# Output projection by column halves, earlier expert loads, and the first expert pair's rows as products with 0/1 marks in a two-layer mixer and expert kernel

## Chip, core and metric

The kernel runs on one core of a Trainium2 chip. The metric is the device time of one execution in microseconds, in the median of several runs.

## What is computed

512 tokens of 1024 features pass two layers. Each layer mixes tokens (layer 0 by latent attention, layer 1 by pooling over windows; both also attend to a memory of 256 rows), applies an output projection to the concatenated mix, and adds a hierarchical mixture of 32 experts. Cut to what matters here:

```python
x = x + jnp.concatenate([mix, xa], axis=-1) @ w_o[i]
h = rmsnorm(x, g_ffn[i])
lg = h @ w_rg + b_rg                 # 4 groups: the best one is taken
le = h @ w_re + b_re                 # 32 experts: the best two within the group
...
for e in range(32):                  # comb: weights of the two experts, else 0
    a = silu(h @ w_gate[e]) * (h @ w_up[e])
    y = y + comb[:, e:e + 1] * (a @ w_down[e])
x = x + y
```

All matrices are fp32; an expert has three of 1 MB (gate and up 1024 x 256, down 256 x 1024), so the experts of a layer are 100.7 MB.

## The kernel before, in words

Tokens lie in four tiles (NT) of 128, features in eight slices (KD) of 128. Each engine runs a program of its own; semaphores order them, and each engine and each DMA queue works in the order in which its program is written. SyncE's queue carries all plain transfers, GpSimd's queue the indirect ones.

**Output projection** (TensorE L1489 to L1532). The mix and the matrix are each split into a high and a low part; a 128 x 512 block of the result is a chain of 24 products (8 slices by high-high, high-low, low-high). The blocks run tile by tile, column half 0 and then 1 within each tile. Every finished block counts `o_full`. VectorE adds it to X (`residual`, L997 to L1027, `o_added`), ScalarE forms the sum of squares (L654), VectorE the normalised row (`xn`, L1023) in `rows2`. TensorE turns a tile's rows (`turn_rows`, L1491) behind the next tile's first block and forms the router's logits (`logits`, L1501) behind its second; the last tile's come behind the last chain. The high parts of the matrix lie in the buffer WIN, the low parts in WE, both of which later hold expert weights.

**Router.** VectorE picks group and experts in a chain of small operations (L1029 to L1075). TensorE counts with 0/1 products how many earlier tokens chose the same expert (`ranks`, L1534 to L1541). From ranks VectorE forms one-hot rows (`RO`, L1085), with which TensorE forms, per pair of experts, a table of 2 x 64 slots: which token sits there (L1548, read into GIDX at L1091) and where its result goes (L1555, read into SIDX at L1099).

**Experts** (`experts`, TensorE L1559 to L1633). 16 pairs. For pair i, GpSimd gathers 128 rows from `xn_dram` by GIDX (L547), TensorE turns them (`rows_T`, L1590), ScalarE and VectorE copy a half each to XGT (L825, L1140), then gate and up products (L1572), silu on ScalarE (L832), product with up on VectorE (L1145), `hidden_T`, down products (L1585), copies to YS (L846, L1152), and a scatter by SIDX to `y_dram` (L556). On TensorE pair i+1's rows are turned between pair i's up products and its hidden transposes. When a pair has more than 64 tokens for an expert, extra rounds run; there are none with these inputs.

**Weights** (SyncE L326 to L376). A ring of three slots holds three pairs. Pair 0 is loaded when the mix is done. SyncE then writes the normalised rows to DRAM as they appear (L352), waits for the last `o_full`, and issues pair 1 and pair 2. After that the refill for pair i waits for pair i-3's up products (`gu_full`) before gate and up, and for its down products (`y_full`) before down:

```python
for i in range(RING, PAIRS):
    sp.wait_ge(sem("gu_full"), PAIRS * l + i - RING + 1)
    load(l, i, 0)
    load(l, i, 1)
    sp.wait_ge(sem("y_full"), PAIRS * l + i - RING + 1)
    load(l, i, 2)
```

A `load` is two transfers of 1 MB, one for each expert. Slot 2 is WIN and XN, slots 0 and 1 are halves of WE; layer 1 begins with slot 1.

## Time and profile before

| | us |
|---|---|
| runs: median (lowest to highest of 3) | 970.08 (966.94 to 972.19) |
| the profiled execution | 968.95 |
| its span, first to last instruction | 967.1 |
| busy in the span: TensorE 79%, VectorE 32%, ScalarE 25%, GpSimd 14% | 767.3, 305.1, 241.7, 139.8 |
| bytes moved: 258.80 MB, mean 268 GB/s | |

The span has 1.85 us around it that no instruction fills. Layer 0's mixing lasts to about 195 us, its output projection to 245, its router to 260, its experts to about 508; layer 1's projection runs from 625 to 675, its experts end at about 937. PE stands for TensorE, DVE for VectorE, ACT for ScalarE, POOL for GpSimd, SP for SyncE; a "q" behind it is the engine's queue of transfers. Times in rows are microseconds from the start of the span.

### The profile page before, as it was taken

The page shows a single profiled execution, that of the slowest core. Times are in us where ns is not written, and L with a number is a line of the kernel's source. Part 1 is how long each engine was busy: PE and PEld are TensorE (multiplying, and loading weights), DVE is VectorE, ACT ScalarE, POOL GpSimd, SP SyncE. Part 2 cuts the span into 40 slices and gives each one's busy share as a digit, 9 for nine tenths or more (in the row PEclk, how much of TensorE's full clock was granted, in tenths as well). Part 3 has the DMA queues.
Part 4 walks back from the last instruction along what each step waited for, and adds up shares of the span by engine and source line. Part 5 has one row for each costly group of instructions (what it writes and reads, how often), then busy time and mean ns, then how long its engine had stood idle before and what let it go on. Part 6 is the DMA issues. An engine that isn't in the chain of part 4 may idle for free. (4 is left out here: it accounts for less than half of the span.)

```text
span 967.1 us, 11732 instructions
## 1 busy us (share of the span) xinstructions
PE 767.3 (79%) x4756; PEld 502.2 (52%) x4756; DVE 305.1 (32%) x593; ACT 241.7 (25%) x532; POOL 139.8 (14%) x168
## 2 busy tenths in 40 slices
PE   5998989799489998778770898899299997777750
PEld 3676455488355554454430687488255554444420
DVE  4146777823511110101017804522511111111106
ACT  4244666511111110101015404411111111111102
POOL 4010011300211111010005400200201110100000
PEclk9999999999689999999995899999599999999995
DMA  9700000071899999999987200251999999999926
GB/s 332 275 1 1 0 1 1 1 304 44 325 406 415 418 421 419 421 418 422 421 359 297 86 1 1 78 232 47 416 414 420 420 419 420 419 420 421 415 114 258
DMA packets 51256, 258.80 MB, mean 268 GB/s; under 512 B 14048, under 2 KB 15104, under 8 KB 26112
## 3 DMA queue, kind: packets, MB, share of 16 engines
q1 hardware_dynamic: 41728, 241.18, 60.9%
q0 software_dynamic: 9472, 16.84, 4.8%
q8 instruction: 40, 0.66, 0.3%
q14 instruction: 16, 0.13, 0.0%
HBM read 251.56 MB, written 23.20 MB: 284 GB/s over the span
## 5 line engine op out<-in xcount | busy, mean ns | idle before, releaser
L1572 PE MATMUL bank<-WE,T 128*64 128x256 f32 x1408 | 162.7, 387 | 27.9 <-DMA WE<-in_w_expert_up_dram 14.1
L1572 PEld LDWEIGHTS bank<-WE,T 128*64 128x64 f32 x1408 | 106.2, 139 | 90.9 <-issue 31.1
L1145 DVE TENSOR_TENSOR T<-bank,T 128x256 f32<-128x256 f32 x32 | 13.6, 425 | 270.5 <-ACT T L832 270.5
L1585 PE MATMUL bank<-WE,T 128*64 128x512 f32 x352 | 80.4, 598 | 17.0 <-ACT T L839 15.5
L556 POOL DMA_INDIRECT expert_rows<-T,SIDX x32 | 32.0, 1001 | 412.3 <-DVE T L1152 412.3
L1572 PE MATMUL bank<-WIN,T 128*64 128x256 f32 x640 | 75.7, 393 | 15.6 <-DMA WIN<-in_w_expert_gate_dram 10.1
L832 ACT ACTIVATE T<-bank 128x256 f32<-128x256 f32 x32 | 12.3, 383 | 259.5 <-PE bank L1572 259.5
L1572 PEld LDWEIGHTS bank<-WIN,T 128*64 128x64 f32 x640 | 49.6, 141 | 45.3 <-issue 17.5
L1152 DVE COPY T<-bank 128x512 f32<-128x512 f32 x32 | 22.1, 692 | 136.8 <-PE bank L1585 136.8
L1585 PEld LDWEIGHTS bank<-WE,T 128*64 128x64 f32 x352 | 25.6, 136 | 56.6 <-issue 37.5
L846 ACT ACTIVATE T<-bank 128x512 f32<-128x512 f32 x32 | 19.1, 597 | 133.4 <-PE bank L1585 133.4
L1566 PE MATMUL bank<-ident,HT 128*128 128x128 f32 x256 | 38.7, 296 | 17.2 <-DMA HT<-xn_rows,GIDX 17.2
L1463 PE MATMUL bank<-ident,XN 128*128 128x128 f32 x80 | 18.6, 392 | 41.0 <-DVE XN L953 31.1
L1523 PE MATMUL bank<-w_out_lo,mixed_hi 128*128 128x512 f32 x128 | 49.9, 390 | 0.0
L1566 PEld LDWEIGHTS bank<-ident,HT 128*128 128x128 f32 x256 | 32.2, 195 | 29.0 <-DMA HT<-xn_rows,GIDX 17.4
L1585 PE MATMUL bank<-XN,T 128*64 128x512 f32 x160 | 38.2, 621 | 9.8 <-issue 7.0
L1523 PE MATMUL bank<-weights_hi,mixed_hi 128*128 128x512 f32 x96 | 38.5, 401 | 0.9 <-POOL w_out_lo L608 0.9
L1463 PEld LDWEIGHTS bank<-ident,XN 128*128 128x128 f32 x80 | 14.3, 209 | 45.8 <-DVE XN L953 33.8
L1484 PE MATMUL bank<-WIN,HT 128*128 128x416 f32 (+1 forms) x128 | 36.3, 446 | 0.0
L547 POOL DMA_INDIRECT HT<-xn_rows,GIDX x32 | 32.6, 1020 | 24.0 <-PE bank L1566 12.1
L1779 PE MATMUL bank<-T,WE 96*128 96x512 f32 (+3 forms) x96 | 32.0, 454 | 0.0
L511 POOL TENSOR_TENSOR w_out_lo<-WE,weights_hi 128x1024 fp32r<-128x1024 f32 x8 | 19.2, 2405 | 82.0 <-ACT weights_hi L692 82.0
(283 smaller groups left out, 1191.1 us busy)
## 6 DMA issues: line engine op xcount, KB each, us to landing
WE<-in_w_expert_gate_dram SPq DMA_DIRECT2D x44, 1024.0 KB, 23.0
WE<-in_w_expert_up_dram SPq DMA_DIRECT2D x44, 1024.0 KB, 23.9
WE<-in_w_expert_down_dram SPq DMA_DIRECT2D x44, 1024.0 KB, 24.5
WIN<-in_w_expert_gate_dram SPq DMA_DIRECT2D x20, 1024.0 KB, 24.4
WIN<-in_w_expert_up_dram SPq DMA_DIRECT2D x20, 1024.0 KB, 24.6
XN<-in_w_expert_down_dram SPq DMA_DIRECT2D x20, 1024.0 KB, 27.6
WE<-in_w_o_dram SPq DMA_DIRECT2D x2, 4096.0 KB, 26.6
xn_rows<-HT SPq DMA_DIRECT2D x8, 512.0 KB, 2.6
```

What stands on the lines that cost most here:

```text
L511: pool.tensor_tensor(OUT_LO[0][:, k, :], w_out[0][:, k, :], W_HI[:, k, :].bitcast(F32), ALU.subtract)\
L547: pool.indirect_dma_start(out=XG[:, b, :], out_offset=None, in_=xn_dram[l], in_offset=bass.IndirectOffsetOnAxis(ap=GIDX[:, i:i + 1], axis= ...
L556: pool.indirect_dma_start(out=y_dram[l], out_offset=bass.IndirectOffsetOnAxis(ap=SIDX[:, i:i + 1], axis=0), in_=YS[:, b, :], in_offset=Non ...
L846: act.activation(YS[:, i % 2, 0:D // 2], bank(6), ACT.Copy).then_inc(sem("ys_act"), 1)
L1152: dve.tensor_copy(YS[:, i % 2, D // 2:], bank(7)).then_inc(sem("ys_dve"), 1)
L1463: ins = pe.transpose(bank(turn_bank(int(n == 3), k))[:, t * P:(t + 1) * P], XN[:, t, k:D:KD], ident[:, :])
L1484: ins = pe.matmul(bank(banks_of(t, j))[:, 0:b - a], tokens[:, k, t * P:(t + 1) * P], w[:, k, a:b], start=(k == 0 and m == 0), stop=(k == K ...
L1523: ins = pe.matmul(bank(2 + n % 4), a[:, k, t * P:(t + 1) * P], w[:, j * 512:(j + 1) * 512], start=(i == 0 and m == 0), stop=(i == KD - 1 a ...
L1566: yield pe.transpose(bank(k // 4)[:, (k % 4) * P:(k % 4 + 1) * P], XG[:, b, k:D:KD], ident[:, :])
L1572: ins = pe.matmul(out_[half(e), :], XGT[:, b, k, half(e)], units[e][:, k * FE:(k + 1) * FE], start=(k == 0), stop=(k == KD - 1))
L1585: ins = pe.matmul(bank(6 + j)[half(e), :], AT[:, k, half(e)], units[e][:, k * D + j * 512:k * D + (j + 1) * 512], start=(k == 0), stop=(k ...
L1779: pe.matmul(bank(b)[:, at:at + width], qT[e][0:QKD, t * P:(t + 1) * P], kT[e][0:QKD, 0:width], start=True, stop=False)
```

## The change

The output matrix is kept, split and loaded as two column halves (`load_out`, `out_hi`, `split_out`), and the projection runs column half 0 for all four tiles, then half 1; the turning of a tile's rows stands in the middle of the next tile's second chain. At half 0's end SyncE issues expert matrices into the regions that this frees: in layer 0 pair 1's up and pair 2's gate, in layer 1 pair 1's gate and down; layer 1 issues pair 2's gate even before. The rest follows behind the last `o_full` as before. In the ring's refill gate now waits for the earlier pair's gate products alone (`gate_full`), up for its up products.

Pair 0 has no gather any more. VectorE forms RM (rank, or a value that matches nothing where the token isn't the expert's) and from it FIRST, a 0/1 mark for each token and each of the 128 slots of pair 0. TensorE multiplies `rows2`, still in SBUF, with these marks: 8 column sets by 4 tiles, 32 fp32 products of 128 x 128 on 128 columns, which give pair 0's rows already turned. They stand ahead of the slot table's products; the gathers of pairs 1 to 3 come behind them. The table for the scatter (L1555) moves behind pair 0's up products (`router_rows`), and VectorE's reading of it to the end of its router.

```diff
-        w_out = [view(WEflat, at, KD, D) for at in OUT_AT]
+        w_out = [view(WEflat, at, 2, KD, D // 2) for at in OUT_AT]
         W_HI = over("WIN", 0, "weights_hi", [P, KD, D], F32R)
+        OUT_HI0 = over("WIN", 0, "w_out_hi_0", [P, 2, KD, D // 2], F32R)
         POOL_LO = over("WE", 2 * RB, "w_pool_lo", [P, KD, D], F32R)
-        OUT_LO = [over("WE", at, f"w_out_lo_{l}", [P, KD, D], F32R) for l, at in enumerate(OUT_AT)]
+        OUT_LO = [over("WE", at, f"w_out_lo_{l}", [P, 2, KD, D // 2], F32R) for l, at in enumerate(OUT_AT)]
         TOK_HI = over("HT", 0, "tokens_hi", [P, KD, S], F32R)
         TOK_LO = over("T", 0, "tokens_lo", [P, KD, S], F32R)
         MIX_HI = over("XN", 0, "mixed_hi", [P, KD, S], F32R)
...
-        POS = view(T, 896, NT, E)
+        POS = view(T, 2816, NT, E)
+        RM = view(T, 2784, NT, PAIR)
+        FIRST = view(T, 3072, NT, P)
         PM = view(T, 1600, 2 * NT, E)
...
-        def out_hi(l, k):
-
-            return OUT_HI[:, k, :] if l == 1 and k < KD // 2 else W_HI[:, k, :]
+        def out_hi(l, j):
+
+            return OUT_HI1[:, :, :] if l == 1 and j == 0 else OUT_HI0[:, j, :, :]
+
+        def load_out(sp, l):
+            for j in range(2):
+                sp.dma_start(w_out[l][:, j], w_o[l][:, j * 512:(j + 1) * 512].rearrange("(k p) n -> p k n", p=P))\
+                    .then_inc(sem("w_out_in"), 16)
...
+                if l == 1:
+                    load(l, 2, 0)
+                sp.wait_ge(sem("o_full"), 2 * NT * l + NT)
+                if l == 0:
+                    load(l, 1, 1)
+                    load(l, 2, 0)
+                else:
+                    load(l, 1, 0)
+                    load(l, 1, 2)
+
                 def rows(t):
...
-                load(l, 1, 0)
+                load(l, 1, 0 if l == 0 else 1)
                 rows(NT - 1)
-                load(l, 1, 1)
-                load(l, 1, 2)
-                for kind in range(3):
-                    load(l, 2, kind)
+                if l == 0:
+                    load(l, 1, 2)
+                load(l, 2, 1)
+                load(l, 2, 2)
                 if l == 1:
                     sp.wait_ge(sem("router_full"), NT * 2)
                     sp.dma_start(gfin, row(g_final).to_broadcast([P, D])).then_inc(sem("gfin_in"), 16)
                 for i in range(RING, PAIRS):
+                    sp.wait_ge(sem("gate_full"), PAIRS * l + i - RING + 1)
+                    load(l, i, 0)
                     sp.wait_ge(sem("gu_full"), PAIRS * l + i - RING + 1)
-                    load(l, i, 0)
                     load(l, i, 1)
                     sp.wait_ge(sem("y_full"), PAIRS * l + i - RING + 1)
...
                 pool.wait_ge(sem("xn_out"), 16 * NT * (l + 1))
+
+                pool.wait_ge(sem("xt_full"), 2 * PAIRS * l + 2)
...
-                for i in range(4):
+                for i in range(1, 4):
                     gather(i)
...
-                eng.wait_ge(sem("o_added"), 2 * NT * (n // 2 - 1) + 2 * t + 2)
+                eng.wait_ge(sem("o_added"), 2 * NT * (n // 2 - 1) + NT + t + 1)
...
-            def split(m, k, w):
-
-                if m == 1:
-                    act.wait_ge(sem("w_pool_in"), 16)
+            def split(k):
+
+                act.wait_ge(sem("w_pool_in"), 16)
+                act.activation(W_HI[:, k, :], w_pool[:, k, :], ACT.Copy).then_inc(sem("w_hi"), 1)
+
+            def split_out(l, n):
+
+                act.wait_ge(sem("w_out_in"), 32 * (l + 1))
+                if l == 0:
+                    act.activation(OUT_HI0[:, :, n, :], w_out[0][:, :, n, :], ACT.Copy).then_inc(sem("w_hi"), 1)
                 else:
-                    act.wait_ge(sem("w_out_in"), 16 * (m // 2 + 1))
-                act.activation(out_hi(m // 2, k), w[:, k, :], ACT.Copy).then_inc(sem("w_hi"), 1)
+                    j, k = n // 4, slice(2 * (n % 4), 2 * (n % 4) + 2)
+                    act.activation(out_hi(1, j)[:, k, :], w_out[1][:, j, k, :], ACT.Copy).then_inc(sem("w_hi"), 1)
             def mem_exp(l, h, tiles=range(NT)):
...
+                    if i == 1:
+
+                        act.wait_ge(sem("slot_pos_ready"), l + 1)
                     act.wait_ge(sem("xt_full"), 2 * g + 1)
...
+
+                def added(j, t):
+                    dve.wait_ge(sem("o_full"), 2 * NT * l + NT * j + t + 1)
+                    part = X[:, t, j * 512:(j + 1) * 512]
+                    dve.tensor_tensor(part, bank(2 + t), part, ALU.add).then_inc(sem("o_added"), 1)
+
                 for t in range(NT):
-                    for j in range(2):
-                        dve.wait_ge(sem("o_full"), 2 * NT * l + 2 * t + j + 1)
-                        part = X[:, t, j * 512:(j + 1) * 512]
-                        dve.tensor_tensor(part, bank(2 + (2 * t + j) % 4), part, ALU.add).then_inc(sem("o_added"), 1)
+                    added(0, t)
+                for t in range(NT):
+                    added(1, t)
...
                 dve.wait_ge(sem("chosen"), l + 1)
+                link(dve.scalar_tensor_tensor(out=RM, in0=AB[:, :, 0:PAIR], scalar=-float(S), in1=bank(7, NT, E)[:, :, 0:PAIR],
+                                              op0=ALU.mult, op1=ALU.add))
+                s = iota_s[:, :].rearrange("p (a e s) -> p a e s", a=1, e=PAIR).to_broadcast([P, NT, PAIR, SLOTS])
+                r = RM.rearrange("p t (e a) -> p t e a", a=1).to_broadcast([P, NT, PAIR, SLOTS])
+                dve.scalar_tensor_tensor(out=FIRST.rearrange("p t (e s) -> p t e s", e=PAIR), in0=s, scalar=-float(S), in1=r,
+                                         op0=ALU.add, op1=ALU.is_equal).then_inc(sem("first_marks"), 1)
                 ranks = bank(7)[:, 0:NT * E].rearrange("p (a n) -> p a n", a=1)
...
+                dve.wait_ge(sem("xt_full"), 2 * PAIRS * l + 2)
+                dve.tensor_copy(XGT[:, 0, 4:8, :], bank(1, 4, P)).then_inc(sem("xgt_dve"), 1)
+
                 dve.wait_ge(sem("table_full"), 2 * l + 1)
                 for b in range(PAIR):
                     rows = slice(b * SLOTS, (b + 1) * SLOTS)
...
+                dve.wait_ge(sem("table_full"), 2 * l + 2)
+                if l == 0:
+
+                    dve.wait_ge(sem("slot_cleared"), 16 * 2)
+                for b in range(PAIR):
+                    rows = slice(b * SLOTS, (b + 1) * SLOTS)
+                    ins = dve.tensor_scalar(SIDX[rows, 0:PAIRS], bank(5)[rows, b:E:PAIR], float(NO_TOKEN), None, ALU.add)
+                link(ins)
+
             def tokens_of(a, b, done, count):
...
-                rows_turned(0)
                 for i in range(PAIRS):
...
-                    pe.wait_ge(sem("o_added"), 2 * (NT * l + t) + 2)
+                    pe.wait_ge(sem("o_added"), 2 * NT * l + NT + t + 1)
...
-                for t in range(NT):
-                    for j in range(2):
-                        n = 2 * t + j
-                        if n >= 4:
-                            pe.wait_ge(sem("o_added"), 2 * NT * l + n - 3)
+                for j in range(2):
+                    for t in range(NT):
+                        if j == 1:
+                            pe.wait_ge(sem("o_added"), 2 * NT * l + t + 1)
                         for i, k in enumerate(MIX_ORDER[l]):
-                            if n == 0:
+                            if j == 0 and t == 0:
                                 pe.wait_ge(sem("tok_lo"), 2 * KD * l + i + 1)
-
-                            high = out_hi(l, k)
-                            for m, (a, w) in enumerate(((MIX_HI, high), (MIX_HI, OUT_LO[l][:, k, :]), (MIX_LO[l], high))):
-                                ins = pe.matmul(bank(2 + n % 4), a[:, k, t * P:(t + 1) * P],
-                                                w[:, j * 512:(j + 1) * 512], start=(i == 0 and m == 0),
+                            if j == 1 and t >= 1 and i == KD // 2:
+                                turn_rows(t - 1)
+
+                            high, low = out_hi(l, j)[:, k, :], OUT_LO[l][:, j, k, :]
+                            for m, (a, w) in enumerate(((MIX_HI, high), (MIX_HI, low), (MIX_LO[l], high))):
+                                ins = pe.matmul(bank(2 + t), a[:, k, t * P:(t + 1) * P], w, start=(i == 0 and m == 0),
                                                 stop=(i == KD - 1 and m == 2))
                         ins.then_inc(sem("o_full"), 1)
-                        if j == 0 and t >= 1:
-                            turn_rows(t - 1)
                         if j == 1 and t >= 1:
                             logits(t - 1)
...
+
+                pe.wait_ge(sem("first_marks"), l + 1)
+                pe.wait_ge(sem("xT_act"), NT * (l + 1))
+                pe.wait_ge(sem("xT_dve"), NT * (l + 1))
+                for t in range(NT):
+                    pe.wait_ge(sem("xn"), TILES[2 * l + 2] + t + 1)
+                for k in range(KD):
+                    for t in range(NT):
+                        ins = pe.matmul(bank(k // 4)[:, (k % 4) * P:(k % 4 + 1) * P], rows2[:, t, k:D:KD], FIRST[:, t, :],
+                                        start=(t == 0), stop=(t == NT - 1))
+                    if k % 4 == 3:
+                        ins.then_inc(sem("xt_full"), 1)
                 pe.wait_ge(sem("slot_values"), 3 * l + 2)
...
+            def router_rows(l):
+
                 pe.wait_ge(sem("slot_values"), 3 * l + 3)
...
-                    pe.wait_ge(sem(f"xg_in_{i % 4}"), 16 * (g // 4 + 1))
+                    pe.wait_ge(sem(f"xg_in_{i % 4}"), 16 * (3 * l + i // 4 if i % 4 == 0 else g // 4 + 1))
...
-                    gate_or_up(i % 2, bank(2 + i % 2)[:, 0:FE], RINGS[slot][0:2])
+                    gate_or_up(i % 2, bank(2 + i % 2)[:, 0:FE], RINGS[slot][0:2]).then_inc(sem("gate_full"), 1)
                     pe.wait_ge(sem(f"up_in_{slot}"), 16 * PAIR * (lap_of(l, i) + 1))
                     gate_or_up(i % 2, bank(2 + i % 2)[:, FE:], RINGS[slot][2:4]).then_inc(sem("gu_full"), 1)
...
-                rows_T(0)
                 for i in range(PAIRS):
                     gate_up(i)
+                    if i == 0:
+                        router_rows(l)
                     if i + 1 < PAIRS:
```

## Rows read from the trace of the kernel before

**Rows 1.** The page's 40 slices of 24.2 us: busy tenths of the DMA engines.
```profile
DMA  9700000071899999999987200251999999999926
```

**Rows 2.** Two windows: busy time by engine, granted clock, DMA share, GB/s.
```profile
core 0: us, PE busy (x) PEld busy (x) DVE busy (x) ACT busy (x) POOL busy (x), PEclk, DMA share, GB/s
200.00:210.00 10.00, 10.00 (x45) 8.29 (x45) 1.70 (x4) 2.63 (x4) 0.00 (x0) 1.00 1.02 427
300.00:400.00 100.00, 88.92 (x654) 51.77 (x652) 12.66 (x21) 13.73 (x28) 16.22 (x16) 0.98 1.02 420
```

**Rows 3.** Timeline of ScalarE in layer 0's experts: start, duration, line, operation, idle before.
```profile
280.52 0.39 ACT L832 ACTIVATE T<-bank 128x256 f32<-128x256 f32 x1 [8.73 <-PE bank L1572]
...
286.09 0.60 ACT L846 ACTIVATE T<-bank 128x512 f32<-128x512 f32 x1 [3.75 <-PE bank L1585]
...
355.40 0.38 ACT L832 ACTIVATE T<-bank 128x256 f32<-128x256 f32 x1 [6.31 <-PE bank L1572]
...
368.63 0.38 ACT L832 ACTIVATE T<-bank 128x256 f32<-128x256 f32 x1 [7.06 <-PE bank L1572]
...
500.31 0.38 ACT L832 ACTIVATE T<-bank 128x256 f32<-128x256 f32 x1 [9.17 <-PE bank L1572]
```

**Rows 4.** The page's DMA queues: packets, MB, share; this one carries gathers and scatters.
```profile
q0 software_dynamic: 9472, 16.84, 4.8%
```

**Rows 5.** Timeline of SyncE: start and duration of each group of issues.
```profile
195.64 0.91 SPq L331 DMA_DIRECT2D WE<-in_w_expert_gate_dram  x2
...
245.44 0.81 SPq L331 DMA_DIRECT2D WE<-in_w_expert_gate_dram  x2
...
255.03 0.93 SPq L331 DMA_DIRECT2D XN<-in_w_expert_down_dram  x2
280.51 0.80 SPq L331 DMA_DIRECT2D WE<-in_w_expert_gate_dram  x2
...
517.41 0.45 SPq L408 DMA_DIRECT2D WE<-in_w_o_dram  x1
...
674.98 0.81 SPq L331 DMA_DIRECT2D WE<-in_w_expert_gate_dram  x2
```

**Rows 6.** Windows of 1 us, columns as in rows 2.
```profile
247.00:248.00 1.00, 1.00 (x10) 0.88 (x9) 0.34 (x3) 0.78 (x4) 0.00 (x0) 1.00 0.74 287
...
274.00:275.00 1.00, 1.00 (x7) 0.56 (x5) 0.00 (x0) 0.00 (x0) 0.00 (x0) 0.50 0.99 406
275.00:276.00 1.00, 1.00 (x12) 0.70 (x9) 0.00 (x0) 0.00 (x0) 0.00 (x0) 0.91 1.07 422
```

**Rows 7.** Timeline of TensorE: last ranks, first pair, one transpose alone, layer 1's ranks.
```profile
255.78 0.27 PE L1539 MATMUL bank<-T,onesb 128*128 128x32 bf16 x4
...
268.74 1.97 PE L1566 MATMUL bank<-ident,HT 128*128 128x128 f32 x8 [8.64 <-DMA HT<-xn_rows,GIDX]
271.61 8.87 PE L1572 MATMUL bank<-WE,T 128*64 128x256 f32 x64 [0.90 <-issue]
...
530.46 0.48 PE L1463 MATMUL bank<-ident,XN 128*128 128x128 f32 x1 [3.31 <-DVE XN L953]
...
685.31 0.27 PE L1539 MATMUL bank<-T,onesb 128*128 128x32 bf16 x4
```

**Rows 8.** Timeline of VectorE: the one-hot rows and the copy of pair 0's second half.
```profile
257.00 1.71 DVE L1085 TENSOR_TENSOR T<-iota_s,T 128x512 bf16<-128x512 f32 x2
...
270.81 0.69 DVE L1140 COPY T<-bank 128x512 f32<-128x512 f32 x1 [7.71 <-PE bank L1566]
```

**Rows 9.** Groups by line and form: records, busy us, mean ns of one; two fp32 products.
```profile
L1484 PE MATMUL bank<-WIN,HT 128*128 128x416 f32 x64 | 23.0, 512 | 0.0
...
L1507 PE MATMUL bank<-WR,T 128*128 128x36 f32 x64 | 7.5, 275 | 0.3 <-ACT T L662 0.3
```

**Rows 10.** Timeline of GpSimd: the issue of the first gather of layer 0.
```profile
259.87 1.16 POOL L547 DMA_INDIRECT HT<-xn_rows,GIDX  x1 [1.71 <-DVE GIDX L1091]
```

**Rows 11.** The output matrix of layer 1: time from issue to landing; its first reader.
```profile
WE<-in_w_o_dram SPq DMA_DIRECT2D x1, 4096.0 KB, 19.8
...
542.51 3.90 ACT L692 ACTIVATE w_out_hi<-WE 128x1024 fp32r<-128x1024 f32 x4
```

More of the change, by code:

```diff
@@ L153, in program @@
         MIX_LO = [over("WE", 2 * RB, "mixed_lo", [P, KD, S], F32R), TOK_LO]
-        OUT_HI = over("WE", KD * D, "w_out_hi", [P, KD // 2, D], F32R)
+        OUT_HI1 = over("WE", KD * D, "w_out_hi_1", [P, KD, D // 2], F32R)
         w_mla = view(WIN, 0, KD, ZW)
@@ L312, in _ @@
             sp.dma_start(w_q.rearrange("p k n -> p (k n)"), feat(w_uq[0])).then_inc(sem("w_qkv_in"), 16)
-            sp.dma_start(w_out[0], w_o[0].rearrange("(k p) n -> p k n", p=P)).then_inc(sem("w_out_in"), 16)
+            load_out(sp, 0)
             for l in range(2):
@@ L407, in _ @@
                     sp.wait_ge(sem("gu_full"), PAIRS)
-                    sp.dma_start(w_out[1], w_o[1].rearrange("(k p) n -> p k n", p=P)).then_inc(sem("w_out_in"), 16)
+                    load_out(sp, 1)
                     sp.wait_ge(sem("y_full"), PAIRS - 2)
@@ L510, in _ @@
                 pool.wait_ge(sem("w_hi"), k + 1)
-                pool.tensor_tensor(OUT_LO[0][:, k, :], w_out[0][:, k, :], W_HI[:, k, :].bitcast(F32), ALU.subtract)\
-                    .then_inc(sem("w_lo"), 1)
+                pool.tensor_tensor(OUT_LO[0][:, :, k, :], w_out[0][:, :, k, :], OUT_HI0[:, :, k, :].bitcast(F32),
+                                   ALU.subtract).then_inc(sem("w_lo"), 1)
             def band_matrices():
@@ L605, in _ @@
                     band_matrices()
-                    for k in range(KD):
-                        pool.wait_ge(sem("w_hi"), 2 * KD + k + 1)
-                        pool.tensor_tensor(OUT_LO[1][:, k, :], w_out[1][:, k, :], out_hi(1, k).bitcast(F32), ALU.subtract)\
-                            .then_inc(sem("w_out_lo"), 1)
+                    for n in range(KD):
+                        j, k = n // 4, slice(2 * (n % 4), 2 * (n % 4) + 2)
+                        pool.wait_ge(sem("w_hi"), 2 * KD + n + 1)
+                        pool.tensor_tensor(OUT_LO[1][:, j, k, :], w_out[1][:, j, k, :], out_hi(1, j)[:, k, :].bitcast(F32),
+                                           ALU.subtract).then_inc(sem("w_out_lo"), 1)
         def turn_bank(m, k):
@@ L684, in turned @@
                     act.activation(TOK_HI[:, k, :], bank(turn_bank(m, k)), ACT.Copy, scale=g).then_inc(sem("tok_hi"), 1)
-            def split(m, k, w):
-                if m == 1:
-                    act.wait_ge(sem("w_pool_in"), 16)
-                else:
-                    act.wait_ge(sem("w_out_in"), 16 * (m // 2 + 1))
-                act.activation(out_hi(m // 2, k), w[:, k, :], ACT.Copy).then_inc(sem("w_hi"), 1)
+            def split(k):
[5 more added lines that the diff above has]
+                    act.activation(OUT_HI0[:, :, n, :], w_out[0][:, :, n, :], ACT.Copy).then_inc(sem("w_hi"), 1)
+                else:
+                    j, k = n // 4, slice(2 * (n % 4), 2 * (n % 4) + 2)
+                    act.activation(out_hi(1, j)[:, k, :], w_out[1][:, j, k, :], ACT.Copy).then_inc(sem("w_hi"), 1)
             def mem_exp(l, h, tiles=range(NT)):
@@ L806, in _ @@
                 for k in SPLITS[m]:
-                    split(0, k, w_out[0])
+                    split_out(0, k)
                 head_exp(2 * m + 1)
@@ L881, in _ @@
             for k in range(KD):
-                split(1, k, w_pool)
+                split(k)
             norm_squares(3)
@@ L885, in _ @@
             for k in range(KD // 2):
-                split(2, k, w_out[1])
+                split_out(1, k)
             for t in range(NT):
@@ L898, in _ @@
             act.wait_ge(sem("zp_full"), 2 * NT)
-            split(2, 4, w_out[1])
+            split_out(1, 4)
             mem_exp(1, 0, (0, 1))
@@ L909, in _ @@
             windows(6)
-            split(2, 5, w_out[1])
+            split_out(1, 5)
             mix_hi(1, 0)
@@ L917, in _ @@
                 mix_hi(1, n)
-            split(2, 6, w_out[1])
-            split(2, 7, w_out[1])
+            split_out(1, 6)
+            split_out(1, 7)
             mem_turned(1, 2)
@@ L1092, in router @@
                         .then_inc(sem("gidx_ready"), 1)
-                dve.wait_ge(sem("table_full"), 2 * l + 2)
-                if l == 0:
-                    dve.wait_ge(sem("slot_cleared"), 16 * 2)
-                for b in range(PAIR):
-                    rows = slice(b * SLOTS, (b + 1) * SLOTS)
-                    ins = dve.tensor_scalar(SIDX[rows, 0:PAIRS], bank(5)[rows, b:E:PAIR], float(NO_TOKEN), None, ALU.add)
-                link(ins)
                 dve.wait_ge(sem("router_act"), 2 * l + 1)
```

## The prediction

> **What bounds the kernel now.** I read the slices of the span first [rows 1]: the DMA engines are full from about 245 to 500 us and again from 675 to 920, which are the two expert stages, and nearly idle in the stage ahead of each. The reader is to see both: full queues where the weights stream, empty ones just before. The windows come next [rows 2]: in 300 to 400 the 16 engines move 420 GB/s, the highest rate that lasts, with TensorE at 89%. The rows of ScalarE's silu, one per pair of experts, say which of the two limits [rows 3]. From pair 0 (280.52) to pair 6 (355.40) the pitch is 74.88 / 6 = 12.48 us, TensorE's own; from pair 7 (368.63) to pair 15 (500.31) it is 131.68 / 8 = 16.46 us. A pair needs 6.29 MB of weights and its gather and scatter, which at 0.263 MB each (16.84 MB over 64 transfers [rows 4]) make 6.82 MB, 16.2 us at 420 GB/s. So the last nine pairs wait for weights, and an expert stage ends when its stream of weights ends. SyncE's issues [rows 5] show where the stream starts: pair 1's gate matrices go out at 245.44, when the projection ends, the last prefetch at 255.03, and the first refill of the ring at 280.51, set by pair 0's gate and up products. Up to there about 14.4 MB were queued (pairs 1 and 2, one xn tile, five gathers), 34 us at 420 GB/s, so the queue was still busy until about 281.3 and the stream had no hole. Flow begins about 1.6 us after the issue: in 247 to 248 it is still 287 GB/s [rows 6].
>
> An expert stage is then worth as many microseconds as bytes leave the stretch behind the projection, less any hole that opens before the refill.
>
> **The change, part by part.** *Loads moved ahead.* In layer 0 pair 1's up and pair 2's gate matrices (4.19 MB, 10.0 us at 420) go out at half projection, in layer 1 pair 2's gate, pair 1's gate and down (6.29 MB, 15.0 us). The projection runs from pair 0's issue at 195.64 to 245.44 [rows 5], so its half comes near 220, and pair 0 (6.29 MB, 15 us) has landed by then. They run beside products only: in 200 to 210 TensorE is busy 10.00 of 10 us while 427 GB/s land [rows 2], so I charge nothing; if that cover failed, it would show as longer chains.
>
> *The gather that goes.* 0.26 MB less in each stream, 0.6 us. Relief: 10.6 us in layer 0 and 15.6 in layer 1.
>
> *The hole that opens.* Behind the projection layer 0 has only 8.9 MB left to prefetch (four matrix pairs, one xn tile): 245.44 + 1.6 + 21.2 = 268.2. Layer 1 has 7.34 MB (three matrix pairs, an xn tile, the final gain of 0.5 MB): 674.98 + 1.6 + 17.5 = 694.1. Then the queue waits for pair 0's gate products, which now release the gate refill by themselves. When do they end?
>
> The ranks end at 255.78 + 0.27 = 256.05 [rows 7]. The small marks operation costs 0.2 us with its step and the wide one, 512 elements, half of the one-hot row's 1.71 us [rows 8], so the products start at 257.3. There are 32 of them (8 column sets by 4 token tiles), fp32, 128 by 128 on 128 columns. No row has this operation. The nearest by shape is the transpose [rows 7], 8 records in 1.97 us at the low clock, one record each. The nearest by kind are ordinary fp32 products [rows 9]: the input projection has 32 products of 416 columns and 64 records in 23.0 us, so two records each and 0.72 us; the logits have 8 products, so 32 in a layer and 64 records, 7.5 us, 0.117 us a record although only 36 columns pass. I take the kind: two records of 0.117 us at 2.4 GHz, double at 1.2 GHz. 64 records are 7.5 us if all run at the high level and 15.0 if none does; these are the ends.
>
> The Trainium skill, "FP8 and Floating Point Precision", section TensorE Precision Notes, says that true FP32 takes four passes through the array. By that rule one product streams 4 x 128 columns, an estimate of 0.213 us at 2.4 GHz or 6.8 us for 32, against 3.7 us for 32 single records at 0.117; the input projection agrees with the rule (0.72 us is 4.15 cycles per column).
>
> Which clock? TensorE has waited for VectorE's router chain and starts at the low level. In the first pair now, transposes start at 268.74 and gate products at 271.61, and the granted clock goes from 0.50 in 274 to 275 to 0.91 in the next [rows 6, 7]: 6.3 us after the first, 3.5 after the second. I take the middle, 4.9 us: up to 262.2 there run 21 records at 0.234, then 43 at 0.117 to 267.2, and the last drains by 267.5. The copy of the second half (0.69 us [rows 8]; the gate followed 0.8 us behind its start before) puts the gate products at 268.4. Gate and up took 8.87 us from 271.61, 3.5 of them at half clock, so 7.1 at full; half of that, 3.5, ends the gate at 271.9. The refill, which waited for the up products too until now, flows from 273.5.
>
> Layer 1 is 429.53 us later at the ranks (685.31), so gate ends at 701.4 and the refill flows from 703.0.
>
> Holes: 273.5 - 268.2 = 5.3 us in layer 0; 703.0 - 694.1 = 8.9 in layer 1. The gathers of pairs 1 to 4 (1.05 MB, 2.5 us) go out from about 268.5, since the index table now stands behind the products, and land mostly in the hole; I count 2.0 us as filled, with ends of 0 and 2.5. Net gain: 10.6 - 3.3 = 7.3 us and 15.6 - 6.9 = 8.7 us, together 16.0.
>
> *The new wait for pair 1.* Its gather is issued near 268.6. The first gather took 8.87 us from issue (259.87) to transposes with full queues [rows 7, 10], which would be 277.5. The gate and up products of pair 0 end at 275.4, the eight products of the scatter table follow, so pair 1's transposes wait between 0 and 2 us. Behind them on TensorE stand pair 0's hidden transposes and down products, on SyncE the refill of the down matrices; but the gate and up refill keeps the queue busy until 283.5, and down products end 5.6 us after the up products (280.52 to 286.09 [rows 3]), at 281 to 283. Cost 0 to 1.5 us a layer; I take 0.
>
> *Parts at no cost.* The projection runs the same 192 products in column halves; the turned rows sit in the middle of a chain, 2.7 us before the logits need them, and behind the last chain the order is as it was. The splits keep their element counts and lie beside attention. The output matrix in two pieces has rows of 2 KB instead of 4: layer 1's was issued at 517.41, landed 19.8 us later at 537.2 and is first read at 542.51 [rows 11], so 5.3 us cover it; without them ScalarE's splits would move, not TensorE. The scatter table's reading and ScalarE's wait for the slot positions lie behind pair 0's gate products and ahead of pair 1's. TensorE's own pitch of 12.48 from an earlier start stays below the stream, so it does not become the bound: even from 275.4, 15 x 12.48 ends at 463, the stream at 493.
>
> **Sum.** The profiled execution took 968.95 us (span 967.1). 968.95 - 16.0 = 953. The median of the runs shown, 970.08, is 1.1 above it and would give 954.
>
> **The rivals.** *The products stay at the low clock.* If the clock rises only behind them, they take 15.0 us, end at 272.6, and gate products run at the low level too: 7.0 us, gate ends at 280.5, about where the first refill went out before. The holes grow by 8.6 us a layer, more than all the net gain: 16.0 - 17.2, some 970. With gate already at the high level it is 277, 10 us lost in all, 963. Taken together: 966. For it: every first pair now begins at 1.2 GHz. Against: the rise came 6.3 us after the first work, in less time than the products last. Chance 0.12, of which 0.03 is faster by over 0.5%.
>
> *Products at the transpose's price.* One record each, 32 in all: 4.9 us at the low level, 21 records, then 11 at 0.117, so they end at 263.8, 3.7 us sooner; 16.0 + 7.4 = 23.4, so 945. Against: both fp32 rows show two records. Chance 0.10.
>
> *Slower: the products do not overlap.* Four products add into the same 128 columns. If each record waited for the one before, and one alone lasts 0.48 us at the low clock (at 530.46 [rows 7]), 64 would take 31 us instead of 10, and the gate would end near 293. The holes grow by 21 us a layer: 968.95 - 16 + 42 = 995. It decides from the point where they eat the 16 us, 8 us a layer, so at 18 us for 32 products, 0.57 each. Against: in the input projection eight products add into one bank, and their records follow at 0.36 us though one lasts 0.51 [rows 9]. Chance 0.04.
>
> **How the numbers follow.** The forecast case has 0.74. Its own ends are the clock (products end 265.1 to 268.5, so plus 4.8 or minus 2), the fill of the hole (plus 1, minus 4) and pair 1's wait (minus 3): 947 to 962. With the transpose's price below, the range is 945 to 962, which leaves out the slow products and most of the low-clock case. A change of 0.5%, about 5 us, is what a measurement of this kernel can tell from none. Faster by more: 0.74 + 0.10 + 0.03 = 0.87; within: 0.09; slower: 0.04.
>
> **What would show it.** In the changed profile the 32 products start near 257 and last about 10 us in 64 records; the first silu comes near 275.5 instead of 280.5; DMA shows a hole of 3 to 5 us near 269 and 7 to 9 near 695, and the issues of up or gate matrices at half projection; pairs 7 to 15 keep their 16.5 us pitch and pair 15's silu stands at 493. Wrong would be: products past 273, a hole above 10 us, a second hole ahead of pair 0's down products, or a late pitch of 12.5, which would mean that weights are no longer the bound.

## The result, and the profile after the change

The changed kernel takes 965.42 us (median; 962.21 to 968.39) where the kernel before, on the same chip, takes 970.47 (966.52 to 972.60): a ratio of 0.9950, 95% interval 0.9939 to 0.9962. It is faster by 5 us. The forecast was 953.0 with a range of 945 to 962, so a gain of 16 us was expected and a third of it came.

The profiled execution of the changed kernel took 962.21 us (span 960.5), the lowest of its runs, so its trace shows a little more gain than the medians: 6.7 us against the 968.95 of the profile before. The slices of the page, DMA engines, 24 us each, stand against [rows 1]:

```profile
DMA  9800000075869999999997300284789999999926
```

Ahead of the first stream a slice that was 1 is now 5, ahead of the second 5 and 1 have become 8 and 4: those are the early loads. But behind them a 9 has become a 6, and in layer 1 two have become 7 and 8: there the queues now run dry. The issues of SyncE show the new order (start, duration, operation; compare [rows 5]):

```profile
216.74 0.80 SPq L339 DMA_DIRECT2D WE<-in_w_expert_up_dram  x2
217.59 1.03 SPq L339 DMA_DIRECT2D WIN<-in_w_expert_gate_dram  x2
244.93 0.81 SPq L339 DMA_DIRECT2D WE<-in_w_expert_gate_dram  x2
...
276.67 1.61 SPq L339 DMA_DIRECT2D WE<-in_w_expert_gate_dram  x2
280.13 1.29 SPq L339 DMA_DIRECT2D WE<-in_w_expert_up_dram  x2
```

Two matrix pairs go out at half projection, the projection itself ends where it did (244.93 against 245.44), and the first refill waits for the gate products alone. But it goes out 31.74 us behind the projection's end; before it was 35.07, forecast were 26.5. What lies between stands in TensorE's timeline (compare [rows 7]):

```profile
255.25 0.27 PE L1581 MATMUL bank<-T,onesb 128*128 128x32 bf16 x4
256.61 15.53 PE L1592 MATMUL bank<-T,HT 128*128 128x128 f32 x64 [1.09 <-DVE T L1119]
271.98 0.55 PE L1602 MATMUL bank<-T 128*128 128x32 bf16 x16
272.97 7.13 PE L1628 MATMUL bank<-WE,T 128*64 128x256 f32 x64 [0.44 <-issue]
280.03 0.36 PE L1611 MATMUL bank<-T 128*128 128x32 bf16 x8
280.24 1.14 PE L1622 MATMUL bank<-ident,HT 128*128 128x128 f32 x8
```

The products start as soon after the ranks as forecast (1.09 us behind the end of the last of them, forecast 1.25) and are 64 records, as forecast, but they last 15.5 us, not 10. Layer 1 repeats it: its 64 last 15.55 us from 681.54. The windows of 1 us (busy by engine, granted clock, DMA share, GB/s; compare [rows 6]) show what this does to the stream:

```profile
257.00:258.00 1.00, 1.00 (x6) 1.00 (x5) 0.97 (x2) 0.00 (x0) 0.94 (x2) 0.50 1.01 426
261.00:262.00 1.00, 1.00 (x6) 1.00 (x5) 0.00 (x0) 0.00 (x0) 0.00 (x0) 1.00 0.99 418
267.00:268.00 1.00, 1.00 (x6) 1.00 (x5) 0.00 (x0) 0.00 (x0) 0.00 (x0) 1.00 0.73 303
268.00:269.00 1.00, 1.00 (x6) 1.00 (x6) 0.00 (x0) 0.00 (x0) 0.00 (x0) 1.00 0.08 33
...
274.00:275.00 1.00, 1.00 (x14) 0.78 (x11) 0.90 (x5) 0.00 (x0) 0.70 (x2) 1.00 0.00 0
...
278.00:279.00 1.00, 1.00 (x12) 0.82 (x10) 0.00 (x0) 0.00 (x0) 0.47 (x1) 1.00 0.55 164
279.00:280.00 1.00, 1.00 (x11) 0.52 (x6) 0.00 (x0) 0.00 (x0) 0.00 (x0) 1.00 1.05 414
```

The prefetch ends at 267.7 (forecast 268.2), and then nothing flows until four gathers trickle in from 275 and the refill from 279: a hole of 11 us where 5.3 were forecast. In layer 1 it reaches from 689.2 to 704, 14.8 us where 8.9 were forecast; the prediction had named a hole above 10 us as a sign that it is wrong. One more thing stands in these rows: 257 to 258 has the granted clock at 0.50 and 261 to 262 at 1.00, yet both windows touch the same six records. TensorE's clock does not set this pace. Two short stretches of the timeline, one at each level, count the records:

```profile
256.61 3.00 PE L1592 MATMUL bank<-T,HT 128*128 128x128 f32 x11 [1.09 <-DVE T L1119]
...
260.78 7.54 PE L1592 MATMUL bank<-T,HT 128*128 128x128 f32 x31
```

That is 0.27 us each below and 0.24 above, with the end of the last one counted in; forecast were 0.234 and 0.117. At half the clock and at all of it the record takes nearly the same. A product has two operands: the stationary one, which TensorE takes in by an instruction of its own (LDWEIGHTS, a weight load), and the moving one. The group of these weight loads (minimum, median and maximum in ns) says that they are long as well, 336 against the 193 of the pairs' transposes on their line:

```profile
L1592 PEld LDWEIGHTS bank<-T,HT x128: 312/336/341, 256.6 to 696.6; 128*128 128x128 f32 x128
```

Where the stream ends is read from ScalarE's silu, of pair 7 and pair 15 in layer 0 and of pair 15 in layer 1 (compare [rows 3]):

```profile
367.82 0.39 ACT L863 ACTIVATE T<-bank 128x256 f32<-128x256 f32 x1 [6.31 <-PE bank L1628]
...
497.72 0.38 ACT L863 ACTIVATE T<-bank 128x256 f32<-128x256 f32 x1 [9.17 <-PE bank L1628]
...
922.78 0.38 ACT L863 ACTIVATE T<-bank 128x256 f32<-128x256 f32 x1 [9.07 <-PE bank L1628]
```

In the kernel before, layer 1's first load and its pair 15 stand here:

```profile
623.87 0.80 SPq L331 DMA_DIRECT2D WE<-in_w_expert_gate_dram  x2
...
930.57 0.38 ACT L832 ACTIVATE T<-bank 128x256 f32<-128x256 f32 x1 [9.07 <-PE bank L1572]
```

Pair 15 comes at 497.72 against 500.31, and in layer 1 at 922.78 against 930.57; layer 1's first load went out 5.1 us earlier (618.74 against 623.87). So each expert stage has gained 2.6 to 2.7 us and the stretch between them 2.5; at the end 1.2 are given back. The 2.5 of the stretch between can't be put down to the change: from pair 15's silu to layer 1's first load it is 123.56 us in the kernel before and 121.02 here, but also 120.91 in the control below, which has nothing of the change, and 123.52 in the first run below, which has all of it. It differs from execution to execution by about what was gained here. The gain of the change is then that of the two stages, 5.3 us (0.5 of it ahead of the first projection's end), close to the 5 of the medians.

### The profile page after: what moved, and what is told of

The parts are those of the page before. It is cut to its first block and busy times, and to the rows that moved or that the text cites. A ratio compares the mean times of both kernels' runs of the same rounds, so it can differ in the third digit from the quotient of the medians.

```text
span 960.5 us, 11966 instructions
## 1 busy us (share of the span) xinstructions
PE 782.9 (82%) x4868; PEld 524.6 (55%) x4868; DVE 307.2 (32%) x597; ACT 241.2 (25%) x532; POOL 138.5 (14%) x166
## 5 line engine op out<-in xcount | busy, mean ns | idle before, releaser
L1628 PE MATMUL bank<-WE,T 128*64 128x256 f32 x1408 | 158.5, 380 | 27.6 <-DMA WE<-in_w_expert_gate_dram 13.4
L1628 PE MATMUL bank<-WIN,T 128*64 128x256 f32 x640 | 72.4, 381 | 15.8 <-DMA WIN<-in_w_expert_gate_dram 7.9
L1628 PEld LDWEIGHTS bank<-WIN,T 128*64 128x64 f32 x640 | 47.5, 137 | 44.3 <-issue 15.3
L1641 PEld LDWEIGHTS bank<-WE,T 128*64 128x64 f32 x352 | 25.3, 136 | 55.2 <-issue 37.7
L1568 PE MATMUL bank<-w_out_hi,mixed_hi 128*128 128x512 f32 x128 | 51.0, 399 | 0.9 <-POOL w_out_lo L630 0.9
L1622 PEld LDWEIGHTS bank<-ident,HT 128*128 128x128 f32 x240 | 29.1, 194 | 10.8 <-issue 10.8
L1622 PE MATMUL bank<-ident,HT 128*128 128x128 f32 x240 | 34.7, 288 | 0.0
L1592 PE MATMUL bank<-T,HT 128*128 128x128 f32 x128 | 31.1, 414 | 2.2 <-DVE T L1119 2.2
```

The source lines that it names most:

```text
L1568: ins = pe.matmul(bank(2 + t), a[:, k, t * P:(t + 1) * P], w, start=(i == 0 and m == 0), stop=(i == KD - 1 and m == 2))
L1592: ins = pe.matmul(bank(k // 4)[:, (k % 4) * P:(k % 4 + 1) * P], rows2[:, t, k:D:KD], FIRST[:, t, :], start=(t == 0), stop=(t == NT - 1))
L1622: yield pe.transpose(bank(k // 4)[:, (k % 4) * P:(k % 4 + 1) * P], XG[:, b, k:D:KD], ident[:, :])
L1628: ins = pe.matmul(out_[half(e), :], XGT[:, b, k, half(e)], units[e][:, k * FE:(k + 1) * FE], start=(k == 0), stop=(k == KD - 1))
L1641: ins = pe.matmul(bank(6 + j)[half(e), :], AT[:, k, half(e)], units[e][:, k * D + j * 512:k * D + (j + 1) * 512], start=(k == 0), stop=(k ...
```

## The experiments

Theory A: the products are slow because their stationary operand, `rows2[:, t, k:D:KD]`, takes every eighth element of a row, 32 bytes apart. Rivals: B, such a product costs 0.243 us whatever it reads; C and D, below, stand with the runs.

**Neighbours instead of every eighth.** VectorE writes the normalised rows so that the 128 features of a product lie side by side; products and transposes then read them without a step.

```
-dve.scalar_tensor_tensor(out=rows2[:, t, :], in0=X[:, t, :], scalar=r, in1=gain, op0=ALU.mult,
+dve.scalar_tensor_tensor(out=rows2[:, t, :].rearrange("p (k a) -> p a k", k=KD),
+                         in0=X[:, t, :].rearrange("p (a k) -> p a k", k=KD), scalar=r,
+                         in1=gain.rearrange("p (a k) -> p a k", k=KD), op0=ALU.mult,
...
-rows2[:, t, k:D:KD], FIRST[:, t, :],
+rows2[:, t, k * P:(k + 1) * P], FIRST[:, t, :],
...
-XG[:, b, k:D:KD], ident[:, :])
+XG[:, b, k * P:(k + 1) * P], ident[:, :])
```

> Computes all of the reference. VectorE writes the normalised rows with their features in the transposed order, so that the products and the experts' transposes read 128 neighbouring features instead of every eighth one; nothing else differs from the kernel after. Theory A (the step of eight elements in the stationary operand is what sets 0.243 us per record): 64 records at 0.117 to 0.125 us once the granted clock is 1.00 and at 0.234 until then, so 9 to 11 us a layer instead of 15.5; the gate load of the refill at about 271.5 instead of 276.7; 5 us less a layer, so about 955 to 957 in all against 965.4. Rival B (an fp32 product of 128 columns that accumulates over four blocks costs 0.243 whatever it reads): 15.5 us again and 965. Rival C (VectorE's permuted write is slow): the products are short but start later, as the norms' operations of 1.1 us each grow; anything up to 965.

Measured: 954.58 us, ratio 0.9827 (0.9800 to 0.9853). TensorE's timeline, the products and the gate behind them, and a stretch of each clock level (the clock passes from 0.50 to 1.00 between 263 and 264):

```profile
258.29 9.92 PE L1594 MATMUL bank<-T,HT 128*128 128x128 f32 x64 [1.09 <-DVE T L1121]
...
269.04 7.13 PE L1630 MATMUL bank<-WE,T 128*64 128x256 f32 x64 [0.44 <-issue]
...
258.67 4.69 PE L1594 MATMUL bank<-T,HT 128*128 128x128 f32 x21
...
263.80 4.41 PE L1594 MATMUL bank<-T,HT 128*128 128x128 f32 x38
```

4.69 / 21 is 0.223 us a record at the low level, 4.41 / 38 is 0.116 at the high one: the two prices of the forecast. Now the price follows the clock. The refill goes out 26.3 us behind the projection's end (246.45), and at 696.17 in layer 1, 26.1 behind:

```profile
272.74 0.80 SPq L339 DMA_DIRECT2D WE<-in_w_expert_gate_dram  x2
```

The gain over the kernel after is what 5.5 us a layer promise. B falls. VectorE's write did grow, from 1.28 to 2.09 us each, but the products start 11.84 us behind the projection's end against 11.68 in the kernel after: C is worth 0.2 us a layer.

**The control: the same layout in the kernel before.** The write and the transposes of the first diff, nothing else.

> The kernel before with the rows written in transposed order and the experts' transposes reading neighbouring features: the control of the run that did so after the change. Computes all of the reference. Theory A (there the 11 us came from the products alone): weight loads of the transposes fall from 193 to 140 ns and VectorE's four writes grow from 1.28 to 2.09 us, neither on the path that sets the end, or up to 1.7 us a layer at the late row tile: 969 to 974. Rival (the layout itself is worth 10 us): 960.

Measured: 970.88 us, ratio 1.0010 (0.9998 to 1.0021). The layout is worth nothing where no product reads it, though the transposes' weight loads got shorter. The 11 us are the products'.

**How large a step?** Two runs of one execution each, with only the product's slice changed.

```
-rows2[:, t, k:D:KD]
+rows2[:, t, (k % 4) * 256 + k // 4:(k % 4) * 256 + k // 4 + 255:2]     # step 2
+rows2[:, t, (k // 4) * 512 + k % 4:(k // 4) * 512 + k % 4 + 509:4]     # step 4
```

> The products' stationary operand is read with a step of two elements instead of eight; pair 0 then sees its features in another order, so its part of the output is another one. Theory A: the record's time lies between that of neighbouring elements and 0.243, nearer to the first, 0.12 to 0.16 us at clock 1.00, so 9 to 12 us for the 64. Rival B: 15.5 us.

> As the run with a step of two, with a step of four elements (16 bytes). Theory A, if the price grows with the step: 0.15 to 0.22 us a record, 11 to 14.5 us for the 64; if it is a matter of any step at all, the same as with two and with eight. Rival B: 15.5 us.

Measured: 954.44 and 965.35 us. The timeline of the step of two at the high clock:

```profile
264.82 3.46 PE L1592 MATMUL bank<-T,HT 128*128 128x128 f32 x28
```

and of the step of four:

```profile
263.57 4.77 PE L1592 MATMUL bank<-T,HT 128*128 128x128 f32 x20
```

0.124 us a record with 8 bytes from element to element, 0.239 with 16, 0.243 with 32. It is no slope but an edge, and it lies between 8 and 16 bytes. The step of two came at the low end of what I expected (0.12 to 0.16), the step of four at the price of eight and not between. The Trainium skill, "SBUF — State Buffer", section Door 1: The DMA port swizzle, says that SBUF serves engines at full rate when at least two accesses in a row fall into one line of 16 bytes. By that rule two fp32 values at a step of two share a line and at a step of four none do; the edge found here agrees. The same note puts what can be stepped for free at 4 fp32; if that means a step of four, 0.239 us differs from it, and the measurement decides.

**Which operand?** The marks become the stationary operand and the rows the moving one: once with the step of eight still in the rows, once on the layout of the first run.

```
-rows2[:, t, k:D:KD], FIRST[:, t, :]
+FIRST[:, t, :], rows2[:, t, k:D:KD]                       # swapped
+FIRST[:, t, :], rows2[:, t, k * P:(k + 1) * P]            # swapped, neighbours
```

> The operands change places: the marks become the stationary operand (neighbouring elements) and the rows the moving one, still with a step of eight; pair 0's blocks come out unturned, so its part of the output is another one. Theory A (only the stationary operand's step is dear): weight loads of the products fall from about 0.336 us to about 0.19, and the 64 records take 8 to 11 us. Rival D (the step is dear wherever it is read): still about 15 us. Rival B: 15.5 us.

> The marks are the stationary operand and the rows the moving one, as in the run with the operands in changed places, but the rows stand in the transposed order, so both operands are neighbouring elements; pair 0's blocks come out unturned, so its part of the output is another one. Theory D (the step is dear in whichever operand it stands): 64 records at about 0.117 us at clock 1.00, 9.5 to 10.5 us in layer 0, against 15.35 with the step in the moving operand. Rival (rows as the moving operand are dear in themselves, marks as the stationary one): 15 us again.

Measured: 959.99 and 951.48 us, one execution each. The timeline of the swapped operands with the step:

```profile
256.44 15.35 PE L1592 MATMUL bank<-HT,T 128*128 128x128 f32 x64 [1.09 <-DVE T L1119]
```

and without it:

```profile
256.66 8.82 PE L1594 MATMUL bank<-HT,T 128*128 128x128 f32 x64 [1.09 <-DVE T L1121]
```

My theory A in its narrow form, that only the stationary operand's step is dear, missed: with the step in the moving operand the weight loads fall to 0.209 us, the matmul records grow to 0.413, and the 64 take 15.35 us all the same. D holds: the step costs in either operand, and without it either order of the operands is quick. Why the swapped run with the step took 959.99, below all runs of the kernel after, though its products last as long, stays open; it is one execution.

**The parts alone.** The loads and halves without the marks (pair 0 by gather again), and the marks and halves without the early loads:

```
loads alone:
-ins = pe.matmul(bank(k // 4)[...], rows2[:, t, k:D:KD], FIRST[:, t, :], ...
-dve.scalar_tensor_tensor(out=FIRST..., op1=ALU.is_equal).then_inc(sem("first_marks"), 1)
-for i in range(1, 4):
+for i in range(4):
     gather(i)
...
marks alone:
-sp.wait_ge(sem("o_full"), 2 * NT * l + NT)
-load(l, 1, 1)
-load(l, 2, 0)
-sp.wait_ge(sem("gate_full"), PAIRS * l + i - RING + 1)
-load(l, i, 0)
 sp.wait_ge(sem("gu_full"), PAIRS * l + i - RING + 1)
+load(l, i, 0)
 load(l, i, 1)
```

> Computes all of the reference. The early loads, the halves of the output projection and the refill behind the gate alone stay; the marks and products are taken out again, so that pair 0's rows come by a gather and its transposes as before. Theory A (the products, at 0.243 us a record, take about as long as the gather that they replace): the gate's load of layer 0's refill at about 276 (gather's rows at 268.7, transposes 2, gate 4.4), of layer 1's at 703 to 705.5; the hole about as long as in the kernel after; 964 to 968. Rival (the marks carry what was gained): 970, as the kernel before.

> Computes all of the reference. The marks, the products and the halves of the projection stay; the order of the loads is that of the kernel before (pairs 1 and 2 behind the whole projection, gate and up of the refill behind both). Theory A: the rows of pair 0 come off no bound, since the weights flow until about 281 in layer 0 whatever the first pair does, and the refill is issued at about 280; only the gather's 0.5 MB of a layer leaves the stream, 1.3 us each; 967.5 to 970.5. Rival (the marks carry what was gained): 965.

Measured: 960.00 us, ratio 0.9902 (0.9880 to 0.9925), for the loads alone; 970.42, ratio 1.0005 (0.9990 to 1.0020), for the marks alone. The second is as expected. With the marks alone the first refill goes out at 279.84 and the queue is full until then (windows as above):

```profile
276.00:277.00 1.00, 1.00 (x12) 0.81 (x10) 0.00 (x0) 0.00 (x0) 0.90 (x1) 1.00 1.02 426
279.00:280.00 1.00, 1.00 (x16) 0.57 (x12) 0.00 (x0) 0.15 (x1) 0.00 (x0) 1.00 1.00 349
```

TensorE's timeline of the marks alone shows that pair 0's rows do not come sooner in this form:

```profile
256.30 15.56 PE L1581 MATMUL bank<-T,HT 128*128 128x128 f32 x64 [1.09 <-DVE T L1108]
...
272.69 7.13 PE L1617 MATMUL bank<-WE,T 128*64 128x256 f32 x64 [0.44 <-issue]
```

The products end 27.3 us behind the projection's end (244.61); the gather's transposes ended 25.3 behind it [rows 5, 7]. Only the gate and up products, at the high clock from their start, make up for it (7.13 us against 8.87). What rows that do come sooner would be worth with the old order of the loads, this run does not show. The loads alone are better than expected (960.00 against 964 to 968): they beat the whole change, so that in this form the marks cost some 5 us. Their timeline says part of it:

```profile
268.94 1.97 PE L1598 MATMUL bank<-ident,HT 128*128 128x128 f32 x8 [9.12 <-DMA HT<-xn_rows,GIDX]
271.81 9.81 PE L1604 MATMUL bank<-WE,T 128*64 128x256 f32 x64 [0.90 <-issue]
```

The refill's issue is 33.0 us behind the projection's end in layer 0 (278.19) and 30.2 in layer 1 (701.69), where TensorE idles 6.54 us for the gather instead of 9.12; with the slow products it is 31.74 and 31.77. That is no gain from the marks in sum. In addition the gathers of pairs 1 to 3 now go out only behind the products, from 273.43, so they run just ahead of the refill; with the loads alone they went out from 261.04, into a full queue. In the windows the refill flows 1 to 2 us behind its issue with the loads alone:

```profile
278.00:279.00 1.00, 1.00 (x12) 0.75 (x10) 0.00 (x0) 0.00 (x0) 0.00 (x0) 1.00 0.00 0
279.00:280.00 1.00, 1.00 (x14) 0.69 (x11) 0.00 (x0) 0.00 (x0) 0.00 (x0) 1.00 0.89 164
280.00:281.00 1.00, 1.00 (x12) 0.69 (x10) 0.00 (x0) 0.00 (x0) 0.00 (x0) 1.00 0.87 369
```

In the kernel after, issued 1.5 us sooner, it is at 414 only from 279 to 280. From the projection's end to pair 15's silu the layers take 252.79 and 252.92 us in the kernel after, 252.10 (245.16 to 497.26) and 249.26 (671.48 to 920.75) with the loads alone: 4.4 of the 5 us. The refill's issue goes out 1.3 us later in layer 0 with the loads alone and 1.6 earlier in layer 1, which in sum is next to nothing; 2.0 and 2.1 are left, for which the place of the gathers is the candidate. No run moves the gathers alone, so this is argued and not shown.

**The same layout without VectorE's write.** The loads of the gate and up matrices deal the features instead, in pieces of 1 KB (neighbours) or of 2 KB (a step of two) in place of 8 KB.

```
-sp.dma_start(RINGS[slot][2 * kind + b], feat(w[l, PAIR * i + b]))
+ gate, up:  src.rearrange("(k p) n -> p k n", p=P)               # pieces of 1 KB, step 1
+ gate, up:  src.rearrange("(c p b) n -> p c (b n)", p=P, b=2)    # pieces of 2 KB, step 2
```

> Computes all of the reference. The kernel after with neighbouring features in the products and the transposes, as in the run with VectorE's permuted write, but the rows are written as they come and the gate and up matrices are loaded with features dealt the other way (rows of 1 KB to a partition instead of 8 KB in one piece). Theory A: the products start 1.4 us earlier than with the permuted write (at about 256.6) and take 10 us; refill at about 271.3; 951 to 954. Rival (pieces of 1 KB cost the stream of weights): the late pairs, 16.3 us apart now, go further apart, and the time is 970 or more.

> Computes all of the reference. The kernel after with the features dealt in twos by the loads of the gate and up matrices (pieces of 2 KB instead of 8 KB), so that the products and the experts' transposes read with a step of two elements while VectorE writes the rows as they come. Theory A: products at 0.117 us a record at clock 1.00 as with the step of two before, 10.4 us in layer 0, begun at about 256.6 as nothing of VectorE's grows; the gate's load of the refill 26.7 us less 1.4 behind the projection's end, 25.3; the stream at 420 GB/s as in the kernel after if pieces of 2 KB flow like those of 8 KB: 951 to 954. Rival (pieces of 2 KB lose part of what pieces of 1 KB lost, 371 GB/s instead of 420): between 960 and 985.

Measured: 1003.26 us, ratio 1.0348 (1.0325 to 1.0371), and 974.94, ratio 1.0055 (1.0034 to 1.0077). The rival holds in both, and my price for VectorE's write was wrong on the way: the products start 11.68 us behind the projection's end, 0.2 sooner than with it and not 1.4. The products are short (9.46 and 10.23 us in layer 0), but the stream pays. A window of 300 to 340 with pieces of 1 KB:

```profile
300.00:340.00 40.00, 38.11 (x284) 21.93 (x286) 6.54 (x11) 7.26 (x15) 6.11 (x6) 1.00 1.07 376
```

and with 2 KB:

```profile
300.00:340.00 40.00, 38.58 (x293) 22.65 (x290) 5.58 (x10) 6.28 (x13) 6.11 (x6) 1.00 1.04 398
```

376 and 398 GB/s stand against the 420 of [rows 2], all at a full DMA share; the down matrices, a third of the weights, still come in pieces of 8 KB in both.

Put side by side: loads alone gain 1.0%, marks alone nothing, both with a step of eight 0.5%, both with neighbours 1.7%. The last is the quickest version that computes all of the output.

## Why the prediction was wrong, point by point

- **What bounds the kernel: held.** The late pairs keep their pitch (497.72 less 367.82 for eight pairs, 16.2 us each, 16.5 before), and the products made shorter by 5.5 us a layer gave back 11. The marks alone gained nothing, but they brought pair 0's rows no sooner either, so they are no proof.
- **Loads moved ahead: held.** The prefetch ended at 267.7 where 268.2 was worked out, and the projection beside the early loads was no longer.
- **Start of the products, 64 records, the copy, the gate at 7.1 us: held.** They begin at 256.61 (forecast 257.3); the gate and up products take 7.13.
- **The price of the products: this step failed.** I took 0.117 us a record at the high clock and 0.234 at the low, from contiguous fp32 products [rows 9], and wrote that no row has this operation. The rows of that group differ from it not only in columns but in how their operand is read. The record costs 0.243 at either clock with a step of 32 bytes, so 15.5 us came instead of 10.2, on the path to the refill in both layers. The runs at steps of one and two give back just the prices that I took. With them the refill comes 26.3 and 26.1 us behind the projection's end, forecast 26.5 and 26.4, and the time is 954.6.
- **The range: too narrow for the same reason.** Its ends took up the clock and the number of records, and none the reading. The transposes [rows 7] read with the same step and could not have shown the price: eight of them take 1.14 us with the step and 1.07 without, while a product's record doubles.
- **The rival of the low clock** gave 966 and its time is the one that came, but not by its mechanism: the granted clock was at 1.00 from 260 on, and the pace did not follow it. The gate products ran at 7.13, not at a half-clock price.
- **The rivals of one record each and of products that don't overlap: fell.** 64 records, and 0.117 us apart once the step is gone.
- **Holes and their fill.** 5.3 us of longer products are as much more hole in each layer, 10.6 of the 16; with them the sum would have been 963.6, and 1.8 to the measured 965.4 are left. The four gathers did land in the hole, as I counted, but the refill then flowed 2.3 us behind its issue, not 1.6, which in two layers is 1.4 of the 1.8.
- **Pair 1's wait: held at 0.** Its transposes follow at 280.24 with no idle time.
- **The rule on four passes.** In this kernel an fp32 product on 128 columns costs 2 x 0.116 = 0.232 us at the high clock. The Trainium skill, "FP8 and Floating Point Precision", section TensorE Precision Notes, has the rule of four passes that the prediction weighed; by it the estimate is 0.213, and the run with neighbours agrees to 9%.

## What to carry to other kernels

Price an operation by a row that also reads its operands as it does: the bytes from one element to the next belong to the form, as the columns and the type do, and a row of another kind (a transpose) with the same step is no proof. A record that takes nearly the same time at both clock levels points away from the clock and at what is read or written; two windows, one at each level, show it. And take a change of two parts apart: here one part alone beat the whole, and the other was worth 0.7% only once its operand lay in neighbouring elements.

## What the runs showed of the hardware

- An fp32 product of 128 by 128 on 128 columns costs nearly the same with 4 or 8 bytes from element to element of its stationary operand (0.116 and 0.124 us a record at 2.4 GHz) and twice as much with 16 or 32 (0.239, 0.243). In the moving operand 32 bytes cost as much (15.35 us for 64 records, 8.82 with 4 bytes); 8 and 16 were not run there. All of it is fp32, so whether bytes or elements count, no run shows. A transpose with 32 bytes pays 6%. Why it is spared is not settled: its one record takes 0.13 us anyway, and the step may hide in that; this is an argument, no run shows it.
- VectorE's two-operand write of 1024 fp32 values a row takes 2.09 us instead of 1.28 when neighbouring results go 512 bytes apart.
- A stream of 1 MB loads flows at 420 GB/s in pieces of 8 KB, and at 398 and 376 when two loads in three come in pieces of 2 and 1 KB, with the engines full. The Trainium skill, "DMA: Bandwidth & Descriptors", section Specifications, names 512 B as the least transfer for line rate; here pieces of twice and four times that, in two thirds of the weights, lost 10% and 5% of the stream, and the measurement decides.
